# Selecting sixteen of 112 sums instead of sixteen of 256 in a product-key layer

## The chip, the core and the metric

The kernel runs on one core of a Trainium2 chip. Its five engines work side by side and meet in semaphores: TensorE (PE; its weight loads are shown as PEld), VectorE (DVE), ScalarE (ACT), GpSimd (POOL) and SyncE (SP), with 16 DMA engines beside them. The metric is the time of one execution on the device, in microseconds.

## The reference, cut to what matters

One encoder layer is applied to two requests of 256 tokens each (width 2048) with the same weights: attention mixers, gates, an output projection, and then a layer of single-neuron experts that are found by product keys. The change concerns the finding. For each token and each of 8 heads there are two lists of 128 key scores; the sixteen best of either list are added in all 256 pairs, and the sixteen best sums name the experts.

```python
v1, i1 = lax.top_k(s[:, :, 0], PEER_TOPK)
v2, i2 = lax.top_k(s[:, :, 1], PEER_TOPK)
cand = (v1[..., :, None] + v2[..., None, :]).reshape(t, PEER_HEADS, PEER_TOPK * PEER_TOPK)
cv, ci = lax.top_k(cand, PEER_TOPK)
e = (jnp.take_along_axis(i1, ci // PEER_TOPK, axis=-1) * PEER_NKEYS
     + jnp.take_along_axis(i2, ci % PEER_TOPK, axis=-1))
g = jax.nn.softmax(cv, axis=-1)
```

Each of the 128 chosen (head, rank) experts of a token then contributes g * gelu(u_e . h) * v_e, with u_e and v_e rows of two tables of 16384 x 2048. Both lists come sorted, largest first. For a pair (a, b), counted from 0, the (a + 1)(b + 1) pairs that stand no later in both lists are at least as large, itself among them. So a pair with (a + 1)(b + 1) over 16 need not be looked at.

## The kernel before

All work of both requests stands in one program, stage by stage; at the end of a stage each engine drains and the others wait for it (`enter`, `leave`). Request 0 goes through normalising, the combined projection, attention, gates, branches, output and key projection (`pq`), and its selection; then request 1 does the same; then the two tables are used. Weights come from HBM in slabs of 128 x 1024 through a ring of four buffers (`w`), which SP's queue fills: the load of slab g waits until the lo part of slab g - 4 has been made. Each slab is split in two parts: ScalarE writes `w_hi` (L343, or L396 from transposed slabs), VectorE subtracts it and writes `w_lo` (`split_lo` L665, `split_turned` L685), and TensorE multiplies three times (hi by hi, hi by lo, lo by hi).

The experts of the two requests are reached in different ways. For request 0, GpSimd gathers one table row per token for each of the 256 (tile, head, rank) places (L325, four buffers), and VectorE takes the dot product of the row with the token (L675) or adds it up (L680); such a step is a "turn", and the turns are put by hand between VectorE's other work through all of request 1 and after. For request 1, the dot products of all 16384 experts are computed densely: TensorE transposes a slab of the u table (`turn_slab`, L1161, eight transposes) and multiplies it (`dot_slab`, L1174, three times eight products); 32 of the 128 blocks of two slabs are done early, beside request 1's selection (`u_blocks`).

The selection stands in VectorE's program, for each request r and each token tile t of 128 tokens (two tiles). `top16` finds the sixteen best of a list in five steps, each over all lists: MAX8 (L950), FIND_INDEX8 (L951, with a MATCH_VALUE_LOAD in front), MATCH_REPLACE8 (L952), MAX8 (L953), FIND_INDEX8 (L954). It runs over the 16 lists of 128 scores, then the 256 sums `cand` are made (L959), and it runs over the 8 lists of sums. L965 subtracts the largest, after which ScalarE may take the exponential (L605). Then, for each half c of the key, the place in the list of sums is decoded (shift by 4, or mask 15: L973, L975; a cast, L976), compared with 0 to 15 (L977), multiplied by the key indices (L981), and summed (L984). `own.after` makes VectorE wait for its own last instruction. Request 0 then writes the row list `eidx` (L988), which releases GpSimd.

In request 1, `beside` puts work between: one slab's lo part (L685), and behind three of four slabs a turn. `top16` calls it after each half of a step, so that the second selection has four operations between two slabs, ten slabs in all. PSUM holds two transposed slabs: TensorE transposes slab j + 1 before it multiplies slab j, and transposes slab j + 2 only when the lo part of slab j has been made. At the end of a tile (32 slabs) VectorE waits for the exponential, which ScalarE's queue holds behind its work on that tile's last slab.

Of the kernel before, what the change touches and what calls it, by code (L numbers as in the profile page):

```python
# [5 lines left out]
F32 = mybir.dt.float32  # L6
F32R = mybir.dt.float32r
BF16 = mybir.dt.bfloat16
U32 = mybir.dt.uint32
ALU = mybir.AluOpType  # L10
# [3 lines left out]
P = 128  # L14
# [18 lines left out]
ROT = 16  # L33
PH, NKEYS, TOPK = 8, 128, 16
SEL = PH * TOPK
N_ROWS = NT * SEL
HALVES, HB = 2, NKEYS // 2
BODY = 8
# [39 lines left out]
def encoder(nc, x, g_mix_b, g_ffn_b, w_in, gains, w_br_a, w_br_b, w_out, w_pq, sub_keys, u_emb, v_emb,  # L78
# [5 lines left out]
    def at(name, offset, shape, dtype):  # L84
        place[name] = nc.alloc_sbuf_tensor_at(name, [P] + shape, dtype, offset=offset)
        return place[name]
# [14 lines left out]
    stat = at("stat", o, [16], F32); o += 64  # L101
    eidx = at("eidx", o, [NT, SEL], U32); o += 2080
    gsel = [at(f"gsel{r}", o + 1024 * r, [NT, SEL], F32) for r in range(REQ)]; o += 2048
    zeros = at("zeros", o, [CT], BF16); o += 1024
    dots = at("dots", o, [NT, SEL], F32); o += 1024
    coef = at("coef", o, [NT, SEL], F32); o += 1024
    o += 64
    R_HT = o; o += 32768
    R_RAW = o; o += 49152
# [42 lines left out]
    ust = at("ust", R_SPLIT + 19296, [N_UNITS, 8], F32)  # L152

    s = at("s", R_OT, [NT, 2 * PH, NKEYS], F32)
    cand = at("cand", R_RAW + 40960, [PH, TOPK * TOPK], F32)
    eq = at("eq", R_OT + 16384, [PH * TOPK, TOPK], F32)
    topv = at("topv", R_RAW + 32768, [2 * PH, TOPK], F32)
    topi = at("topi", R_RAW + 33792, [2 * PH, TOPK], U32)
# [2 lines left out]
    ci = at("ci", R_RAW + 36352, [PH, TOPK], U32)  # L161
    cpart = at("cpart", R_RAW + 36864, [SEL], U32)
    cpf = at("cpf", R_RAW + 37376, [SEL], F32)
    keys = at("keys", R_RAW + 37888, [2, NT, SEL], F32)
    esum = at("esum", R_RAW + 39936, [SEL], F32)
    gsum = at("gsum", R_RAW + 40448, [PH], F32)
# [45 lines left out]
    phases, g, a = [], 0, 0  # L212
# [41 lines left out]
    def leave(eng, me):  # L254
        eng.drain().then_inc(done[me], 1)  # L255

    block_cm = nc.Block()
    with block_cm as block:
# [57 lines left out]
        def _(pool):  # L316
            for table, emb in enumerate((u_emb, v_emb)):
                for k in range(N_ROWS):
                    n_ = N_ROWS * table + k
                    t, c = k // SEL, k % SEL  # L320
# [335 lines left out]
        def _(dve):  # L656
            own, qk_own = Counter(dve_own), Counter(dve_qk_own)
# [10 lines left out]
            def turn(n_):  # L668

                table, k = n_ // N_ROWS, n_ % N_ROWS  # L670
                t, c = k // SEL, k % SEL
# [77 lines left out]
            for r in range(REQ):  # L749
# [102 lines left out]
                for u in range(N_UNITS):  # L852
# [9 lines left out]
                    else:  # L862
                        own.after(dve, dve.reciprocal(ust[:, u, 6:8], ust[:, u, 4:6]))
                        for t in range(NT):
                            ins = dve.tensor_scalar(prob[:, u % 2, t * TOK:(t + 1) * TOK], prob[:, u % 2, t * TOK:(t + 1) * TOK],
                                                    ust[:, u, 6 + t:7 + t], None, ALU.mult)
# [72 lines left out]
                for t in range(NT):  # L939
                    dve.wait_ge(s_out, 8 * r + 4 * t + 4)  # L940

                    def top16(values, val, idx, m):
# [13 lines left out]
                    top16(lambda k: s[:, t, k, :], lambda k: topv[:, k, :], lambda k: topi[:, k, :], 2 * PH)  # L956
                    own.after(dve, dve.tensor_copy(topf[:, :, :], topi[:, :, :]))
                    pairs_v = topv[:, :, :].rearrange("p (h c) k -> p h c k", c=2)
                    own.after(dve, dve.tensor_tensor(  # L959
                        cand[:, :, :].rearrange("p h (a b) -> p h a b", a=TOPK),  # L960
                        pairs_v[:, :, 0, :].unsqueeze(3).to_broadcast([P, PH, TOPK, TOPK]),
                        pairs_v[:, :, 1, :].unsqueeze(2).to_broadcast([P, PH, TOPK, TOPK]), ALU.add))
                    beside(r, 2)
                    top16(lambda k: cand[:, k, :], lambda k: cv[:, k, :], lambda k: ci[:, k, :], PH)
                    dve.tensor_tensor(gsel[r][:, t, :].rearrange("p (h k) -> p h k", h=PH), cv[:, :, :],  # L965
# [1 line left out]
                    cflat = ci[:, :, :].rearrange("p h k -> p (h k)")  # L967
                    pairs_i = topf[:, :, :].rearrange("p (h c) k -> p h c k", c=2)
                    beside(r)
                    for c in range(2):  # L970

                        if c == 0:
                            own.after(dve, dve.tensor_scalar(cpart[:, :], cflat, 4, None, ALU.logical_shift_right))  # L973
                        else:
                            own.after(dve, dve.tensor_scalar(cpart[:, :], cflat, 15, None, ALU.bitwise_and))  # L975
                        own.after(dve, dve.tensor_copy(cpf[:, :], cpart[:, :]))  # L976
                        own.after(dve, dve.tensor_tensor(eq[:, :, :], cpf[:, :].unsqueeze(2).to_broadcast([P, SEL, TOPK]),  # L977
                                                         iota[:, 0:TOPK].unsqueeze(1).to_broadcast([P, SEL, TOPK]), ALU.is_equal))
                        beside(r, 1)
                        eqh = eq[:, :, :].rearrange("p (h k) a -> p h k a", h=PH)  # L980
                        own.after(dve, dve.tensor_tensor(eqh, eqh, pairs_i[:, :, c, :].unsqueeze(2).to_broadcast([P, PH, TOPK, TOPK]),  # L981
                                                         ALU.mult))
                        beside(r, 2)
                        own.after(dve, dve.tensor_reduce(keys[:, c, t, :], eq[:, :, :], AX.X, ALU.add))  # L984
                        beside(r)
# [14 lines left out]

            assert taken[0] + G_TURNS == N_ROWS
            for h in range(HALVES):
# [55 lines left out]
                for b in range(HB - b0):  # L1058
# [15 lines left out]
                    if h == 0 and b == 20:  # L1074
                        assert took[0] == G_TURNS
                        dve.wait_ge(used, ROWS + N_ROWS)
                        dve.drain().then_inc(dots_done, 1)
# [17 lines left out]
                for t in range(NT):  # L1095
                    for c in range(4):
                        ins = dve.tensor_tensor(total[:, t, c * CT:(c + 1) * CT], ps[:, 4 * t + c, :], total[:, t, c * CT:(c + 1) * CT], ALU.add)
                ins.then_inc(total_done, 1)
                leave(dve, "dve"); n += 1
            assert taken[0] == 2 * N_ROWS  # L1100
            dve.drain().then_inc(acc_done, 1)
# [306 lines left out]
```

## Time and profile before

| what | value |
|---|---|
| time, median of 3 runs | 3956.74 us (3953.98 to 3960.98) |
| profiled execution | 3945.66 us, span 3943.9 us |
| TensorE busy | 3518.9 us, 89% of the span |
| VectorE busy | 3009.7 us, 76% |
| ScalarE, GpSimd busy | 1410.2 us (36%), 676.5 us (17%) |
| moved by DMA | 1100.54 MB, mean 279 GB/s |
| chain that ended last, by engine | TensorE 67%, VectorE 21%, DMA 6%, ScalarE 3% |
| mean granted clock of TensorE | 0.948 |
| selection of request 0 | about 851 to 959 us |
| selection of request 1 | about 1940 to 2234 us |

A busy share is an average over stages that have different limits; the chain of work that ended last is followed back from the last instruction to what released each step. The clock is given as a share of full speed, 2.4 GHz; 0.5 is its lower level, 1.2 GHz. The "idle before" of an instruction is its engine's idle time just ahead of it, and behind the arrow stands what ended it. An instruction's duration reaches into that of the next, so the distance between two starts can be shorter than the first one's duration.

### The profile page before, as it was taken

What the parts mean: (1) busy time and instruction counts of PE and PEld (TensorE: products, weight loads), DVE (VectorE), ACT (ScalarE), POOL (GpSimd) and SP (SyncE); (2) the same over time, 40 slices, a digit from 0 to 9 for tenths busy, and PEclk for the clock granted to TensorE, in tenths of its full rate; (3) what the DMA queues carried; (4) which work ended last, traced back from release to release, by engine and by line L of the source; (5) the groups of instructions that cost most, each with busy time, mean ns of one, the idle gap of its engine ahead of it and who ended that gap; (6) DMA issues with size and microseconds to landing.
All of it is one profiled execution on the core that took longest, in us unless ns stands there. A gap on an engine that the chain in (4) does not pass through costs nothing.

```text
span 3943.9 us, 58745 instructions
## 1 busy us (share of the span) xinstructions
PE 3518.9 (89%) x22556; PEld 3187.3 (81%) x22558; DVE 3009.7 (76%) x3742; ACT 1410.2 (36%) x2027; POOL 676.5 (17%) x516
## 2 busy tenths in 40 slices
PE   8997999861998469988998899999989999999997
PEld 6876998761776359977988899987869999997775
DVE  4664445458898877887799877789878788888887
ACT  4544433431454124333322222234432222224443
POOL 0000000000222532221211111122321111112221
PEclk9999999985999679999999999999999999999999
DMA  6661656531998789998887766699998888889997
GB/s 205 192 181 33 181 176 203 182 123 67 364 351 325 287 289 363 365 349 315 301 304 277 271 257 251 250 342 383 375 359 313 304 317 314 300 316 347 365 362 303
DMA packets 288315, 1100.54 MB, mean 279 GB/s; under 512 B 24848, under 2 KB 25232, under 8 KB 219024
## 3 DMA queue, kind: packets, MB, share of 16 engines
q1 hardware_dynamic: 208640, 528.55, 38.7%
q0 software_dynamic: 73728, 536.90, 36.3%
q10 hardware_dynamic: 5776, 32.80, 2.2%
q8 instruction: 108, 1.77, 0.2%
q14 instruction: 63, 0.52, 0.0%
HBM read 1087.67 MB, written 10.49 MB: 278 GB/s over the span
## 4 chain that ended last, share of the span: by engine, by line
PE 67%; DVE 21%; DMA 6%; ACT 3%; issue 2%; DVEq 0%; ACTq 0%; PEldq 0%; PEld 0%; SPq 0%
PE ps L1130 16%; PE ps L1174 15%; PE ps L1366 13%; PE ps L1126 11%; DVE rows L675 6%; PE ps L1213 5%; PE ps L1161 5%; DVE w_lo L665 3%; DMA w<-v_emb 3%; DVE w_lo L685 2%; ACT w_hi L343 1%; DMA w<-w_out 1%; DMA w<-w_in 1%; DVE acc L680 1%; PE ps L1251 1%
## 5 line engine op out<-in xcount | busy, mean ns | idle before, releaser
L665 DVE TENSOR_TENSOR w_lo<-w,w_hi 128x1024 fp32r<-128x1024 f32 x752 | 918.5, 1224 | 550.1 <-ACT w_hi L343 546.9
L343 ACT ACTIVATE w_hi<-w 128x1024 fp32r<-128x1024 f32 x752 | 796.8, 1061 | 1234.6 <-PE ps L1130 385.0
L325 POOL DMA_INDIRECT rows<-u_emb,eidx x256 | 351.3, 1372 | 2077.1 <-DVE dots L675 1155.9
L680 DVE SCALAR_TENSOR_TENSOR acc<-rows,coef,acc 128x2048 f32<-128x2048 f32 x256 | 600.1, 2344 | 0.1
L675 DVE CUSTOM_DVE_ANT_0 rows<-rows,h 128x2048 f32<-128x2048 f32 x256 | 583.3, 2283 | 1.9 <-ACTq L255 1.9
L325 POOL DMA_INDIRECT rows<-v_emb,eidx x256 | 325.0, 1269 | 1152.1 <-DVE acc L680 1115.9
L396 ACT ACTIVATE w_hi<-ps 128x1024 fp32r<-128x1024 f32 x256 | 262.7, 1027 | 630.6 <-PE ps L1161 614.5
L685 DVE TENSOR_TENSOR w_lo<-ps,w_hi 128x1024 fp32r<-128x1024 f32 x256 | 312.2, 1219 | 197.4 <-ACT w_hi L396 196.5
L1174 PE MATMUL ps<-ht_hi,w_hi 128*128 128x256 f32 x2048 | 324.5, 304 | 6.0 <-ACT w_hi L396 6.0
L1174 PE MATMUL ps<-ht_hi,w_lo 128*128 128x256 f32 x2048 | 290.9, 285 | 32.3 <-DVE w_lo L685 32.2
L1126 PE MATMUL ps<-w_hi,ht_hi 128*128 128x512 f32 x1024 | 280.1, 396 | 23.6 <-ACT w_hi L343 23.4
L1126 PE MATMUL ps<-w_lo,ht_hi 128*128 128x512 f32 x1024 | 278.7, 394 | 21.9 <-DVE w_lo L665 21.9
L1174 PEld LDWEIGHTS ps<-ht_hi,w_lo 128*128 128x128 f32 x2048 | 263.9, 192 | 38.6 <-DVE w_lo L685 38.2
L1174 PE MATMUL ps<-ht_lo,w_hi 128*128 128x256 f32 x2048 | 294.5, 288 | 0.0
L1366 PE MATMUL ps<-w_hi,c_lo 128*128 128x512 f32 x1024 | 283.6, 399 | 6.9 <-DVE c_lo L1088 5.7
L1161 PE MATMUL ps<-ident,w 128*128 128x128 f32 x2048 | 280.4, 283 | 7.4 <-ACTq L255 6.7
L1366 PE MATMUL ps<-w_hi,c_hi 128*128 128x512 f32 x1024 | 277.2, 393 | 9.9 <-ACT c_hi L633 6.0
L1174 PEld LDWEIGHTS ps<-ht_hi,w_hi 128*128 128x128 f32 x2048 | 277.4, 201 | 7.0 <-issue 4.0
L1126 PE MATMUL ps<-w_hi,ht_lo 128*128 128x512 f32 x1024 | 277.7, 394 | 0.0
L1366 PE MATMUL ps<-w_lo,c_hi 128*128 128x512 f32 x1024 | 275.6, 391 | 0.0
L1174 PEld LDWEIGHTS ps<-ht_lo,w_hi 128*128 128x128 f32 x2048 | 273.0, 198 | 0.0
L1161 PEld LDWEIGHTS ps<-ident,w 128*128 128x128 f32 x2048 | 242.8, 147 | 8.3 <-ACTq L255 6.1
(180 smaller groups left out, 4640.2 us busy)
## 6 DMA issues: line engine op xcount, KB each, us to landing
w<-w_in SPq DMA_DIRECT2D x320, 512.0 KB, 3.8
w<-u_emb SPq DMA_DIRECT2D x256, 512.0 KB, 5.9
w<-v_emb SPq DMA_DIRECT2D x256, 512.0 KB, 7.7
w<-w_out SPq DMA_DIRECT2D x64, 512.0 KB, 5.4
w<-w_pq SPq DMA_DIRECT2D x64, 512.0 KB, 6.2
w<-w_br_b SPq DMA_DIRECT2D x32, 512.0 KB, 4.6
w<-w_br_a SPq DMA_DIRECT2D x16, 512.0 KB, 4.6
xin<-x ACTq DMA_DIRECT2D x3, 2048.0 KB, 7.9
```

The costliest lines, as they stand in the source:

```text
L325: pool.indirect_dma_start(rows[:, n_ % ROWS, :], None, emb, bass.IndirectOffsetOnAxis(ap=eidx[:, t, c:c + 1], axis=0)).then_inc(row_in[n_ ...
L343: act.activation(w_hi[:, j % 2, :, :], w[:, j % RING, :, :], ACT.Copy).then_inc(hi_ready, 1)
L396: act.activation(w_hi[:, j % 2, :, :], ps[:, 2 * (j % 2):2 * (j % 2) + 2, :], ACT.Copy).then_inc(hi_ready, 1)
L665: dve.tensor_tensor(w_lo[:, j % 2, :, :], w[:, j % RING, :, :], w_hi[:, j % 2, :, :].bitcast(F32), ALU.subtract).then_inc(lo_ready, 1)
L675: dve.tensor_tensor_reduce(out=row, in0=row, in1=h2[0][:, t, :], scale=1.0, scalar=0.0, op0=ALU.mult, op1=ALU.add, accum_out=dots[:, t, c: ...
L680: dve.scalar_tensor_tensor(acc[:, t, :], row, coef[:, t, c:c + 1], acc[:, t, :], ALU.mult, ALU.add).then_inc(used, 1)
L685: dve.tensor_tensor(w_lo[:, j % 2, :, :], ps[:, 2 * (j % 2):2 * (j % 2) + 2, :], w_hi[:, j % 2, :, :].bitcast(F32), ALU.subtract).then_inc ...
L1126: ins = pe.matmul(ps[:, b0 + t, :], other[:, k, t * P:(t + 1) * P], wt[:, j % 2, kk, :], start=start, stop=stop)
L1130: ins = pe.matmul(ps[:, b0 + q // 2, (q % 2) * TOK:(q % 2 + 1) * TOK], wt[:, j % 2, kk, q * P:(q + 1) * P], other[:, k, :], start=start an ...
L1161: ins = pe.transpose(ps[:, 2 * (j % 2) + k // 4, k % 4 * P:(k % 4 + 1) * P], w[:, j % RING, k // 4, k % 4 * P:(k % 4 + 1) * P], ident[:, :])
L1174: ins = pe.matmul(ps[:, 4 + par, 0:TOK], wt[:, c, k // 4, k % 4 * P:(k % 4 + 1) * P], other[:, 8 * c + k, :], start=(c == 0 and part == 0 ...
L1366: ins = pe.matmul(ps[:, 4 * t + 2 * c + k, :], cf[:, b % 2, t * P:(t + 1) * P], wt[:, j % 2, k, :], start=False, stop=True, skip_group_che ...
```

## The change

The list of sums is cut to 112: the first four of the first list are paired with all sixteen of the second (64 sums), the other twelve with the first four (48 sums). `top16` runs over 112 elements, and its index is decoded in another way: for the first key max(i >> 4, (i >> 2) - 12), for the second (i & 3) plus, where i < 64, (i & 12). The casts and the two shifts (or masks) are made side by side in buffers of twice the width.

```diff
@@ -33,6 +33,9 @@
 ROT = 16
 PH, NKEYS, TOPK = 8, 128, 16
 SEL = PH * TOPK
+FULL, STUB = 4, 4
+N_FULL = FULL * TOPK
+N_CAND = N_FULL + (TOPK - FULL) * STUB
 N_ROWS = NT * SEL
 HALVES, HB = 2, NKEYS // 2
 BODY = 8
@@ -152,7 +155,7 @@
     ust = at("ust", R_SPLIT + 19296, [N_UNITS, 8], F32)
 
     s = at("s", R_OT, [NT, 2 * PH, NKEYS], F32)
-    cand = at("cand", R_RAW + 40960, [PH, TOPK * TOPK], F32)
+    cand = at("cand", R_RAW + 40960, [PH, N_CAND], F32)
     eq = at("eq", R_OT + 16384, [PH * TOPK, TOPK], F32)
     topv = at("topv", R_RAW + 32768, [2 * PH, TOPK], F32)
     topi = at("topi", R_RAW + 33792, [2 * PH, TOPK], U32)
@@ -161,6 +164,8 @@
     ci = at("ci", R_RAW + 36352, [PH, TOPK], U32)
     cpart = at("cpart", R_RAW + 36864, [SEL], U32)
     cpf = at("cpf", R_RAW + 37376, [SEL], F32)
+    cpart2 = at("cpart2", R_RAW + 45056, [2, SEL], U32)
+    cpf2 = at("cpf2", R_RAW + 46080, [2, SEL], F32)
     keys = at("keys", R_RAW + 37888, [2, NT, SEL], F32)
     esum = at("esum", R_RAW + 39936, [SEL], F32)
     gsum = at("gsum", R_RAW + 40448, [PH], F32)
@@ -956,10 +961,12 @@
                     top16(lambda k: s[:, t, k, :], lambda k: topv[:, k, :], lambda k: topi[:, k, :], 2 * PH)
                     own.after(dve, dve.tensor_copy(topf[:, :, :], topi[:, :, :]))
                     pairs_v = topv[:, :, :].rearrange("p (h c) k -> p h c k", c=2)
-                    own.after(dve, dve.tensor_tensor(
-                        cand[:, :, :].rearrange("p h (a b) -> p h a b", a=TOPK),
-                        pairs_v[:, :, 0, :].unsqueeze(3).to_broadcast([P, PH, TOPK, TOPK]),
-                        pairs_v[:, :, 1, :].unsqueeze(2).to_broadcast([P, PH, TOPK, TOPK]), ALU.add))
+                    for a0, na, nb, c0 in ((0, FULL, TOPK, 0), (FULL, TOPK - FULL, STUB, N_FULL)):
+                        ins = dve.tensor_tensor(
+                            cand[:, :, c0:c0 + na * nb].rearrange("p h (a b) -> p h a b", a=na),
+                            pairs_v[:, :, 0, a0:a0 + na].unsqueeze(3).to_broadcast([P, PH, na, nb]),
+                            pairs_v[:, :, 1, 0:nb].unsqueeze(2).to_broadcast([P, PH, na, nb]), ALU.add)
+                    own.after(dve, ins)
                     beside(r, 2)
                     top16(lambda k: cand[:, k, :], lambda k: cv[:, k, :], lambda k: ci[:, k, :], PH)
                     dve.tensor_tensor(gsel[r][:, t, :].rearrange("p (h k) -> p h k", h=PH), cv[:, :, :],
@@ -970,10 +977,18 @@
                     for c in range(2):
 
                         if c == 0:
-                            own.after(dve, dve.tensor_scalar(cpart[:, :], cflat, 4, None, ALU.logical_shift_right))
+                            dve.tensor_scalar(cpart2[:, 0, :], cflat, 4, None, ALU.logical_shift_right)
+                            own.after(dve, dve.tensor_scalar(cpart2[:, 1, :], cflat, 2, None, ALU.logical_shift_right))
+                            own.after(dve, dve.tensor_copy(cpf2[:, :, :], cpart2[:, :, :]))
+                            own.after(dve, dve.scalar_tensor_tensor(cpf[:, :], cpf2[:, 1, :], float(FULL - N_FULL // STUB), cpf2[:, 0, :],
+                                                                    ALU.add, ALU.max))
                         else:
-                            own.after(dve, dve.tensor_scalar(cpart[:, :], cflat, 15, None, ALU.bitwise_and))
-                        own.after(dve, dve.tensor_copy(cpf[:, :], cpart[:, :]))
+                            dve.tensor_scalar(cpart2[:, 0, :], cflat, STUB - 1, None, ALU.bitwise_and)
+                            dve.tensor_scalar(cpart2[:, 1, :], cflat, TOPK - STUB, None, ALU.bitwise_and)
+                            own.after(dve, dve.tensor_copy(cpf[:, :], cflat))
+                            own.after(dve, dve.tensor_copy(cpf2[:, :, :], cpart2[:, :, :]))
+                            own.after(dve, dve.scalar_tensor_tensor(cpf[:, :], cpf[:, :], float(N_FULL), cpf2[:, 1, :], ALU.is_lt, ALU.mult))
+                            own.after(dve, dve.tensor_tensor(cpf[:, :], cpf[:, :], cpf2[:, 0, :], ALU.add))
                         own.after(dve, dve.tensor_tensor(eq[:, :, :], cpf[:, :].unsqueeze(2).to_broadcast([P, SEL, TOPK]),
                                                          iota[:, 0:TOPK].unsqueeze(1).to_broadcast([P, SEL, TOPK]), ALU.is_equal))
                         beside(r, 1)
```

## Rows read from the trace of the kernel before

**Rows 1.** Busy time by stretch: stretch, length, each engine, granted clock, DMA share, GB/s.

```profile
851.10:959.15 108.05, 2.81 (x26) 2.61 (x24) 106.21 (x420) 4.29 (x7) 3.88 (x4) 0.53 0.16 59
...
2000.00:2041.00 41.00, 39.70 (x334) 39.14 (x333) 41.00 (x87) 12.20 (x15) 6.55 (x7) 1.00 0.88 311
...
2581.00:2945.00 364.00, 356.12 (x1538) 285.47 (x1536) 320.49 (x260) 153.81 (x190) 104.93 (x64) 1.00 0.98 373
```

**Rows 2.** Timeline, request 0's second tile: start, us, instruction, idle time before it.

```profile
924.50 0.29 DVE L957 CAST topf<-topi 128x256 f32<-128x256 uint32 x1
924.83 2.29 DVE L959 TENSOR_TENSOR cand<-topv 128x2048 f32<-128x2048 f32 x1
...
942.51 0.29 DVE L965 TENSOR_TENSOR gsel<-cv 128x128 f32<-128x128 f32 x1
942.72 0.22 DVE L973 TENSOR_SCALAR cpart<-ci 128x128 uint32<-128x128 uint32 x1
...
942.97 0.23 DVE L976 CAST cpf<-cpart 128x128 f32<-128x128 uint32 x1
...
968.82 5.72 PE L1153 MATMUL ps<-ident,x 128*128 128x128 f32 x32 [114.91 <-DVE x L738]
```

**Rows 3.** Groups by line, the selection steps: count, busy us, mean ns of one.

```profile
L951 DVE FIND_INDEX8 topi<-topv,s 128x8 uint32<-128x128 f32 x64 | 16.8, 283 | 0.0
...
L952 DVE MATCH_REPLACE8 s<-topv,s 128x128 f32<-128x128 f32 x64 | 16.8, 275 | 0.0
...
L950 DVE MAX8 topv<-s 128x8 f32<-128x128 f32 x64 | 13.0, 276 | 20.0 <-ACT s L595 19.9
...
L951 DVE FIND_INDEX8 ci<-cv,cand 128x8 uint32<-128x256 f32 x32 | 12.8, 420 | 0.0
...
L952 DVE MATCH_REPLACE8 cand<-cv,cand 128x256 f32<-128x256 f32 x32 | 12.7, 411 | 0.0
...
L950 DVE MAX8 cv<-cand 128x8 f32<-128x256 f32 x32 | 11.0, 411 | 0.1
```

**Rows 4.** Timeline, request 0's first tile: runs of MAX8.

```profile
851.10 3.19 DVE L950 MAX8 topv<-s 128x8 f32<-128x128 f32 x16 [11.05 <-ACT s L595]
...
873.12 2.71 DVE L950 MAX8 cv<-cand 128x8 f32<-128x256 f32 x8
```

**Rows 5.** Timeline, request 1's first tile: TensorE, VectorE, ScalarE.

```profile
1995.81 1.22 PE L1174 MATMUL ps<-ht_hi,w_lo 128*128 128x256 f32 x8 [2.06 <-DVE w_lo L685]
...
1996.86 1.87 PE L1161 MATMUL ps<-ident,w 128*128 128x128 f32 x8
...
2000.33 1.20 DVE L685 TENSOR_TENSOR w_lo<-ps,w_hi 128x1024 fp32r<-128x1024 f32 x1
...
2002.19 1.03 PE L1161 MATMUL ps<-ident,w 128*128 128x128 f32 x8
...
2009.67 1.04 PE L1161 MATMUL ps<-ident,w 128*128 128x128 f32 x8
...
2013.42 1.04 PE L1161 MATMUL ps<-ident,w 128*128 128x128 f32 x8
...
2028.35 1.22 PE L1174 MATMUL ps<-ht_hi,w_lo 128*128 128x256 f32 x8 [0.65 <-DVE w_lo L685]
...
2030.48 1.02 ACT L396 ACTIVATE w_hi<-ps 128x1024 fp32r<-128x1024 f32 x1 [3.62 <-PE ps L1161]
...
2034.45 1.20 DVE L685 TENSOR_TENSOR w_lo<-ps,w_hi 128x1024 fp32r<-128x1024 f32 x1
...
2069.03 1.22 PE L1174 MATMUL ps<-ht_hi,w_lo 128*128 128x256 f32 x8 [1.84 <-DVE w_lo L685]
...
2070.08 1.04 PE L1161 MATMUL ps<-ident,w 128*128 128x128 f32 x8
```

**Rows 6.** DMA issues of 2000 to 2041: count, KB each, median us to landing.

```profile
w<-u_emb SPq DMA_DIRECT2D x10, 512.0 KB, 6.0
```

**Rows 7.** Chain that ended last, its longest load: start, us, what.

```profile
3876.03 15.74 DMA w<-v_emb
```

## The prediction, made before the changed kernel was timed

> **What bounds the kernel now.** I read the page's 40 slices first: TensorE is nearly full almost everywhere, and the one hole of TensorE beside a full VectorE is the stretch near 850 to 970 us, the selection of request 0. The busy time by stretch puts numbers on it: from 851.10 to 959.15 VectorE works 106.21 of 108.05 us and TensorE 2.81 [rows 1]. The timeline then shows who waits: TensorE's next work, L1153, begins at 968.82 after 114.91 us of idleness, behind the end of that stretch, a barrier and the normalising of request 1 [rows 2]. So every microsecond that VectorE saves in this selection should come off the total.
>
> Request 1 is another case. Its selection runs between `split_turned` (L685) and row turns (L675), while TensorE works on the U blocks. In 2000 to 2041 VectorE is busy 41.00 of 41.00 us, TensorE 39.70, the DMA engines 0.88 of their time at 311 GB/s [rows 1]. VectorE sets the pace there, with two others close behind; whether a saving passes through has to be worked out slab by slab.
>
> **What the change removes.** The second selection has 40 operations per token tile (8 heads by five steps), and there are four tiles (two requests by two). The groups by line give each operation at 128 and at 256 elements: MAX8 276 and 411 ns, FIND_INDEX8 283 and 420, MATCH_REPLACE8 275 and 411 [rows 3]. That is 135 to 137 ns per 128 elements, 1.06 ns per element. Operations overlap their neighbours, so durations could mislead; the distance of starts does not: sixteen MAX8 at 128 take 3.19 us, eight at 256 take 2.71 [rows 4], which with the last one's duration gives (3.19 - 0.276) / 15 = 0.194 and (2.71 - 0.411) / 7 = 0.328 us, the same difference. From 256 to 112 elements is 144 fewer, so 0.152 us each and 40 x 0.152 = 6.08 us per tile.
>
> The candidate sum falls from 2048 elements to 512 + 384, in two instructions. It takes 2.29 us now [rows 2]. A 128-element sum lasts 0.29 us, and its unwaiting successor starts 0.21 us after it (L965, L973 [rows 2]); at 1.06 ns per element the 512 part costs 0.21 + 0.41 = 0.62, the 384 part 0.29 + 0.27 + 0.03 = 0.59 with the wait behind it. 2.33 - 1.21 = 1.12 us saved per tile.
>
> **What it adds.** First half of the decoding: one more shift, whose successor doesn't wait (0.22 less the overlap of 0.08, so 0.14), a cast of 256 in place of 128 elements (0.29 less 0.23, 0.06), one scalar_tensor_tensor (0.29, as the two-input L965, with 0.03 to the next start, 0.32): 0.52 us. Second half: one more mask (0.14), a cast of the index (0.26, as L973 to L976 start to start, 0.25, and 0.01 of difference), the wider cast (0.06), one scalar_tensor_tensor and one sum (0.32 each): 1.10 us. Together 1.62 per tile [rows 2]. Bounds: 1.0 if none of the added waits costs anything, 1.84 if the unwaiting ones overlap with nothing. I take 1.62, which follows the rows operation by operation. The fused add-and-maximum, the fused compare-and-multiply and the sum whose second operand runs over four elements at a time stand in no row of mine; I price them as the other two-input operations of their size.
>
> Net per tile: 6.08 + 1.12 - 1.62 = 5.58 us, between 5.3 and 6.2.
>
> The row L965 to L973 bears on a rule of the Trainium skill. VectorE: DVE Perf Modes, section "The DRAIN you can't avoid", says that an operation can't start until the pipe in front of it has emptied, and that leaving out the semaphore between two saves nothing. The row disagrees: 0.21 us between starts where the first lasts 0.29, against 0.25 between starts behind a waited 0.22. By the rule the shift and the mask would cost 0.25 each and the first sum 0.73, and the net would be 5.25 us per tile; by the row it is 5.58.
>
> **Request 0: 2 x 5.58 = 11.2 us, all of it on the path.** Nothing covers it: TensorE idles throughout, and ScalarE's exponential needs only `shifted`. What is late next is the load of `gvec`, issued behind the stage's barrier; it moves with it. The first row gathers start earlier and finish in the same hole.
>
> **Request 1.** Two tiles again, but each is tied to TensorE. Between the lo parts of slabs 12 and 20 lie 8 groups of four selection operations: 2000.33 to 2034.45, so 17.06 us per four slabs [rows 5]. With 4 x 0.152 = 0.61 off per slab that becomes 14.6. TensorE needs 3.75 us per slab, 15.0 per four (from the start of one slab's transposes to the next: 2009.67, 2013.42 [rows 5]). The two meet, so I look at VectorE's lead: how long w_hi has been ready when its lo part starts. For slab 20 it is 2034.45 - 2031.50 = 2.95 us now [rows 5]. VectorE will come earlier by 1.12 (the sum) and nine groups of 0.61: 6.6 us. TensorE will come earlier too: by 1.12 where it waits for slab 10's lo part (2.06 us), by 0.65 where it waits at 2028.35, and by 1.6 us of low clock. That last one: behind the wait of 2.06 us the eight transposes at 1996.86 take 1.87 us, against 1.04 at 2.4 GHz, and the next ones start after 5.33 us instead of 3.75; behind the wait of 1.84 us they take 1.04 [rows 5], so that behind one of 0.9 I expect no fall. 2.95 - 6.6 + 3.4 = -0.3: at its tightest place VectorE waits some 0.3 us for TensorE, and in the index loop behind it, where VectorE's operations are 2.3 us long, it is the late one again. If the clock still falls there, the wait is 1.9. I take 0.3 per tile.
>
> The added decoding sits in front of L977, before a lo part for which TensorE already waits: 1.84 us at 2069.03 [rows 5]. That wait grows by up to 1.1 + 0.5, to about 3.4 us, and I count one more fall of the clock: 1.6 us of TensorE, most of which the later waits of the same loop take up, 0.5 left at the tile's end, where VectorE waits for ScalarE's exponential, behind TensorE's last slab.
>
> Request 1: 2 x (5.58 - 0.3) - 0.5 = 10.1 us.
>
> **Sum.** 11.2 + 10.1 = 21.3 us. The profiled execution took 3945.66 us (its span 3943.9 and 1.8 around it), so its like would take 3924.4. The median of the runs shown is 3956.74, 11.1 above the profiled one; on that footing 3956.7 - 21.3 = 3935.4 us.
>
> **Rivals.**
> *TensorE or the loads keep request 1 where it is.* Then only request 0 gains: 3956.7 - 11.2 = 3945.5. For it: TensorE at 97% and the DMA engines at 0.88 in that stretch; shortened by 5.5 of 41 us the same bytes want 359 GB/s. Against it: the V stage moves 373 GB/s [rows 1], so the rate is there, and a slab's load is issued when the lo part of the fourth slab before is done, some three slabs or 11 us ahead of its transposes, and the median landing time is 6.0 us [rows 6]. Partial forms of it lie between 3935 and 3945.
> *The change doesn't do what it says:* the selection operations cost at 112 elements what they do at 128. Then 16 x 1.06 ns x 160 operations = 2.7 us are missing: 3938. The rows have only these two widths, and nothing in them speaks for a step.
> *The low clock stays through the rest of the index loop.* After the longer wait, slabs 28 to 31 of each tile run at 1.2 GHz, some 7 us each instead of 3.75: 13 us per tile, less 2 of waits, and nearly the whole gain is gone: 3957. The fall at 1996.86 was over at 2002.19, where the transposes take 1.03 us again [rows 5]; that speaks against it. TensorE: Matmul & The Clock Gate of the Trainium skill, Part 1, calls the low level the default, released by activity; 1996.86 agrees that a wait brings it, and no row here has a wait of 3.4 us with slabs behind it.
> *Slower than before: loads come too late.* At the higher rate each slab of request 1's second selections waits for its w. The longest load on the chain that ended last, in a V stage, took 15.74 us [rows 7]. 22 slabs are concerned; to eat 21.3 us and 8 more each has to lose 1.3 us on the pace forecast, 3.75 + 1.3 = 5.1 us per slab, 20 us per four loads in flight. Behind each load come the transposes (1.0), w_hi (1.0) and the lo part (1.2 [rows 5]), so it would have to take some 17 us. At 15.74 each the time would be 3956; beyond that point it is slower, and nothing on that chain takes so long.
>
> **How the numbers follow.** Forecast 0.76; request 1 not gaining 0.12; the 128-element price 0.07; long low clock 0.03; late loads 0.02. The range: unit costs give 3932 (6.2 per tile in all four) to 3939.5 (5.3, with 1.9 us of waiting in request 1); the runs shown differ by 4 us from their median, which makes 3929 at the lower end, and the upper goes to 3944, most of the way to the first rival. About 0.2%, 8 us, is what a measurement of this kernel can tell from no change; faster by that is below 3948.8, where the forecast and the first two rivals lie. Faster 0.93, same 0.05, slower 0.02.
>
> **What would show it.** MAX8, FIND_INDEX8 and MATCH_REPLACE8 at 112 elements near 258 to 266 ns; two sums near 0.7 and 0.55 us; VectorE's 108 us in request 0 down to about 97, and L1153's idle time to 104; between lo parts of slabs 12 and 20 in request 1 some 30 us instead of 34.12, with waits of VectorE on w_hi of a few tenths; TensorE waiting over 3 us once in each second index loop. It is wrong if VectorE idles there for over 2 us per tile, if TensorE waits for w, or if an added operation takes more than 0.4 us.

## The result, and the profile after

The changed kernel took 3928.41 us (median of six executions, 3919.06 to 3933.07), the kernel before beside it 3957.89 (six, 3953.98 to 3960.98): a ratio of 0.9924, 95% interval 0.9910 to 0.9937. That is 29.5 us less, where 21.3 were forecast, and 0.6 us below the low end of the range. The profiled execution took 3926.25 us (span 3924.4). Both selections came out nearly as worked out; the question was where the other 8 us came from.

The groups by line of the changed kernel (count, busy us, mean ns, idle before) answer to [rows 3]:

```profile
L956 DVE FIND_INDEX8 ci<-cv,cand 128x8 uint32<-128x112 f32 x32 | 8.0, 268 | 0.0
...
L957 DVE MATCH_REPLACE8 cand<-cv,cand 128x112 f32<-128x112 f32 x32 | 7.9, 259 | 0.0
...
L955 DVE MAX8 cv<-cand 128x8 f32<-128x112 f32 x32 | 6.2, 261 | 0.1
```

All three lie within 2 ns of the forecast 258 to 266 and of the straight line through 128 and 256 elements. The starts agree: eight MAX8 now take 1.51 us (the row at 872.94 below), so their distance is (1.51 - 0.261) / 7 = 0.178 us against 0.328 in [rows 4]: 0.150 less each, where 0.152 was forecast.

The timeline of request 0's first tile (start, us, instruction) shows the candidate sums and the decoding:

```profile
871.75 1.16 DVE L965 TENSOR_TENSOR cand<-topv 128x512 f32<-128x512 f32 x2
872.94 1.51 DVE L955 MAX8 cv<-cand 128x8 f32<-128x112 f32 x8
...
882.50 0.22 DVE L980 TENSOR_SCALAR cpart<-ci 128x128 uint32<-128x128 uint32 x1
882.63 0.22 DVE L981 TENSOR_SCALAR cpart<-ci 128x128 uint32<-128x128 uint32 x1
882.89 0.29 DVE L982 CAST cpf<-cpart 128x256 f32<-128x256 uint32 x1
883.22 0.29 DVE L983 SCALAR_TENSOR_TENSOR cpf<-cpf 128x128 f32<-128x128 f32 x1
883.54 2.29 DVE L992 TENSOR_TENSOR eq<-cpf,iota 128x2048 f32<-128x2048 f32 x1
...
890.51 0.23 DVE L986 TENSOR_SCALAR cpart<-ci 128x128 uint32<-128x128 uint32 x1
890.66 0.22 DVE L987 TENSOR_SCALAR cpart<-ci 128x128 uint32<-128x128 uint32 x1
890.79 0.22 DVE L988 CAST cpf<-ci 128x128 f32<-128x128 uint32 x1
891.04 0.29 DVE L989 CAST cpf<-cpart 128x256 f32<-128x256 uint32 x1
891.37 0.29 DVE L990 SCALAR_TENSOR_TENSOR cpf<-cpf,cpf 128x128 f32<-128x128 f32 x1
891.70 0.29 DVE L991 TENSOR_TENSOR cpf<-cpf,cpf 128x128 f32<-128x128 f32 x1
892.03 2.29 DVE L992 TENSOR_TENSOR eq<-cpf,iota 128x2048 f32<-128x2048 f32 x1
```

The two sums and the step to the next operation take 872.94 - 871.75 = 1.19 us (forecast 1.21). The first decoding takes 883.54 - 882.50 = 1.04, the second 892.03 - 890.51 = 1.52. The same stretches of the kernel before, from the shift or mask (L973, L975) to the comparison (L977), in the timeline of its first tile:

```profile
888.69 0.22 DVE L973 TENSOR_SCALAR cpart<-ci 128x128 uint32<-128x128 uint32 x1
...
889.20 2.29 DVE L977 TENSOR_TENSOR eq<-cpf,iota 128x2048 f32<-128x2048 f32 x1
...
896.17 0.23 DVE L975 TENSOR_SCALAR cpart<-ci 128x128 uint32<-128x128 uint32 x1
...
896.70 2.29 DVE L977 TENSOR_TENSOR eq<-cpf,iota 128x2048 f32<-128x2048 f32 x1
```

They took 0.51 and 0.53. That is 1.52 us added, forecast 1.62. No added operation is over 0.29.

In the busy time by stretch of the changed kernel (the columns of [rows 1]), the first row is the selection of request 0; the second lies in that of request 1:

```profile
852.05:948.84 96.79, 2.80 (x26) 2.61 (x24) 94.77 (x434) 4.29 (x7) 3.88 (x4) 0.54 0.17 65
1986.00:2017.00 31.00, 31.00 (x268) 31.00 (x266) 31.00 (x77) 9.76 (x12) 5.62 (x6) 1.00 0.96 348
```

The stretch of 108.05 us became 96.79, 11.26 less. TensorE's next work waits as much less, in the timeline of the changed kernel:

```profile
958.53 1.73 PE L1168 MATMUL ps<-ident,x 128*128 128x128 f32 x7 [103.67 <-DVE x L743]
```

103.67 for 114.91 [rows 2]: 11.24 us, and 11.2 were forecast. In request 1 VectorE and TensorE are now both busy all the time, and the DMA engines 0.96 of it at 348 GB/s. The timeline there, first tile, lo parts of slabs 12 and 20 and TensorE's waits for lo parts:

```profile
1982.37 1.22 PE L1189 MATMUL ps<-ht_hi,w_lo 128*128 128x256 f32 x8 [0.92 <-DVE w_lo L690]
1983.43 1.04 PE L1176 MATMUL ps<-ident,w 128*128 128x128 f32 x8
...
1986.29 1.20 DVE L690 TENSOR_TENSOR w_lo<-ps,w_hi 128x1024 fp32r<-128x1024 f32 x1
...
2015.62 1.20 DVE L690 TENSOR_TENSOR w_lo<-ps,w_hi 128x1024 fp32r<-128x1024 f32 x1
...
2051.10 2.08 PE L1189 MATMUL ps<-ht_hi,w_lo 128*128 128x256 f32 x8 [3.18 <-DVE w_lo L690]
2052.98 1.72 PE L1176 MATMUL ps<-ident,w 128*128 128x128 f32 x8
...
2057.40 1.03 PE L1176 MATMUL ps<-ident,w 128*128 128x128 f32 x8
...
2070.87 0.29 DVE L1008 TENSOR_REDUCE gsum<-gsel 128x8 f32<-128x128 f32 x1 [4.02 <-ACT gsel L610]
```

The eight slabs take 29.33 us instead of 34.12 (forecast: some 30). The wait of 2.06 [rows 5] is 0.92, and the transposes behind it take 1.04: no fall of the clock, as forecast. In the index loop, the stretch of VectorE's comparisons, products and sums of 2.3 us, TensorE waits 3.18 us once (forecast about 3.4); the clock falls there (granted 0.51 from 2051.10 to 2054.45, the transposes take 1.72 us) and is back at 2.4 GHz with the next transposes (1.03). At the tile's end VectorE waits 4.02 us for the exponential; in the timeline of the kernel before it was 3.75:

```profile
2088.53 0.29 DVE L993 TENSOR_REDUCE gsum<-gsel 128x8 f32<-128x128 f32 x1 [3.75 <-ACT gsel L605]
```

One sign is missing: VectorE's wait of 0.3 us for w_hi. In this profile there is none in the tile, but it is close: slab 20's lo part starts at 2015.62, 0.15 us after its w_hi is done (2015.47), where the kernel before had 2.95.

Stage by stage (us, read from the timelines between marks that are the same in every kernel, each the first or the last work of one line) the profiles of several kernels stand like this. "Between" are request 1's stages ahead of its selection; what stands ahead of request 0's selection and the last 13 us are left out. n1 is the kernel before once more, n2 and p2 the changed one:

```
                      request 0   between    request 1   U half 0  V half 0  U half 1  V half 1  span
                      selection              selection
before                   127.8     968.2       291.9      346.5     361.7     608.0     380.6   3943.9
n1 (before again)        128.7     972.7       291.9      346.5     370.1     610.6     369.8   3950.3
after                    116.6     966.2       280.9      347.1     369.2     609.7     374.7   3924.4
n2 (after again)         116.3     971.9       282.1      349.0     365.7     607.8     374.8   3926.9
p2 (after again)         116.5     966.3       280.9      347.0     365.3     607.7     371.5   3917.4
n3 (request 0 only)      116.4     966.1       292.4      347.2     365.1     608.4     369.7   3923.8
n4 (request 1 only)      128.6     968.7       282.0      346.5     366.4     611.0     373.6   3936.9
```

With the change request 0's selection is 11.2 to 12.4 us shorter and request 1's 9.8 to 11.5 (11.0 between the first and the third line), and each repeats within 1.2 us. Other stages scatter more: between the first two lines, two executions of the same kernel, the V stages differ by 8 and 11 us in opposite directions, and the stages between by 4.5. From the first line to the third the selections give 22.2 us and the spans differ by 19.5, so everything else together took 2.7 us more, not less.

### The profile page after: what moved, and what is told of

Read it like the earlier page. It is cut to its first block, busy times and chain, and to the rows that moved or that the text cites. A ratio compares the mean times of both kernels' runs of the same rounds, so it can differ in the third digit from the quotient of the medians.

```text
span 3924.4 us, 58773 instructions
## 1 busy us (share of the span) xinstructions
PE 3515.7 (90%) x22556; PEld 3183.2 (81%) x22558; DVE 2985.5 (76%) x3770; ACT 1409.8 (36%) x2027; POOL 676.1 (17%) x516
## 4 chain that ended last, share of the span: by engine, by line
PE 68%; DVE 19%; DMA 6%; ACT 3%; issue 2%; DVEq 0%; ACTq 0%; PEldq 0%; PEld 0%; SPq 0%
PE ps L1145 16%; PE ps L1189 15%; PE ps L1141 13%; PE ps L1381 12%; DVE rows L680 6%; PE ps L1228 5%; PE ps L1176 5%; DMA w<-v_emb 3%; DVE w_lo L670 3%; DVE w_lo L690 2%; ACT w_hi L348 1%; DMA w<-w_out 1%; DVE acc L685 1%; PE ps L1266 1%; DMA w<-w_in 1%
## 5 line engine op out<-in xcount | busy, mean ns | idle before, releaser
L1141 PE MATMUL ps<-w_lo,ht_hi 128*128 128x512 f32 x1024 | 279.6, 395 | 22.1 <-DVE w_lo L670 21.8
```

What stands on the lines that cost most here:

```text
L1141: ins = pe.matmul(ps[:, b0 + t, :], other[:, k, t * P:(t + 1) * P], wt[:, j % 2, kk, :], start=start, stop=stop)
```

## Experiments

Each set of kernels ran beside fresh executions of the kernel before. Before any of them two theories stood: the change is worth its two selections, some 22 us, and the other 7 of the 29.5 are scatter (A); or those 7 us are lasting, because something in the changed kernel shortens later stages too (B). B has two forms: the later stages gain because they begin earlier, or they gain whenever they begin.

**The two kernels again, and each half of the change.** n1 is the kernel before without an edit, n2 the changed kernel without one. n3 and n4 have the change in one request only (n3 as shown, n4 with `r == 1`); where `new` is false, the decoding is that of the kernel before:

```diff
...
+                    new = r == 0
+                    cand = cand_new if new else cand_old
-                    for a0, na, nb, c0 in ((0, FULL, TOPK, 0), (FULL, TOPK - FULL, STUB, N_FULL)):
+                    for a0, na, nb, c0 in ((0, FULL, TOPK, 0), (FULL, TOPK - FULL, STUB, N_FULL)) if new else ((0, TOPK, TOPK, 0),):
...
-                        if c == 0:
+                        if not new:
...
+                        elif c == 0:
```

Expected of n1:

> The kernel before, unchanged, timed against itself. Both theories: within 0.1% of before (some 4 us). Its profile is a second look at how long each stage takes: theory B needs the V stages of before to be longer here than in the first profile (361.7 us for the first, 393.3 us from the end of the second u half to the end), theory A only says that they scatter by some 7 us from one execution to the next.

Of n2:

> The change, unchanged, timed again. Theory A (the selections alone: 11.2 us in request 0, 11.0 in request 1, as the two profiles show stage by stage; the rest of the 29.5 us between the medians is scatter of the stages that wait for loads): 21 to 24 us less than before, ratio 0.994 to 0.9947. Theory B (the earlier selections also shorten a later stage, for good): 28 to 31 us less, ratio 0.992 to 0.993.

Of n3:

> Only request 0 selects from 112 sums, request 1 as before. Theory A: 11 us less than before, ratio 0.9972, and L1153's idle time near 104 us as in the whole change. Theory B: 11 us and whatever part of the extra 7 us hangs on request 0's earlier end, so 13 to 18 us less. If TensorE limited request 1's selection (the rival that it gains nothing there), the whole change would be no faster than this one.

Of n4:

> Only request 1 selects from 112 sums, request 0 as before. Theory A: 10 to 11 us less than before, ratio 0.9973. Theory B: 10 to 11 us and the other part of the extra 7 us. Under theory A the two single parts add up to the whole, 22 us; under B their sum and the whole may differ, and one of them is over 13 us.

Measured, beside 29 executions of the kernel before (median 3948.2, 3938.51 to 3962.23): n1 3950.10, ratio 1.0000 (0.9987 to 1.0012). n2 3924.24, ratio 0.9940 (0.9924 to 0.9956), 24 us less. n3 3941.73, ratio 0.9977 (0.9964 to 0.9991). n4 3938.74, ratio 0.9978 (0.9966 to 0.9990). The halves give 6.5 and 9.5 us by medians, 10.5 and 9.1 by means; from the stage lengths above 11.4 and 9.9. All fit within the intervals, 5 to 6 us wide to either side; so the totals of this set do not part A from B. The stage lengths speak for A: n1's two V stages are together 2.4 us shorter than in the first profile of the kernel before, where B needed them longer, and n3's L1177 (L1153 of the kernel before) waits 103.69 us as in the whole change. The rival "TensorE keeps request 1 where it is" would have made n2 no faster than n3; it is 17 us faster. The set also shows that the executions of one kernel lie up to 24 us apart.

In n2 the lead that I had forecast to run out did so, with late loads in front of it (timeline, request 1's first tile, TensorE and VectorE):

```profile
2003.81 1.09 PE L1176 MATMUL ps<-ident,w 128*128 128x128 f32 x8 [0.62 <-DMA w<-u_emb]
2006.00 1.22 DVE L690 TENSOR_TENSOR w_lo<-ps,w_hi 128x1024 fp32r<-128x1024 f32 x1 [0.21 <-ACT w_hi L401]
...
2011.83 1.09 PE L1176 MATMUL ps<-ident,w 128*128 128x128 f32 x8 [0.31 <-DMA w<-u_emb]
...
2021.51 1.23 DVE L690 TENSOR_TENSOR w_lo<-ps,w_hi 128x1024 fp32r<-128x1024 f32 x1 [0.88 <-ACT w_hi L401]
```

TensorE waits for w, a sign that I had named as proving me wrong; it does, by 0.9 us in one profile of three of the changed kernel, and request 1's selection is then 282.1 instead of 280.9.

n4's selection of request 1 is 282.0 by another way. Its timeline, first tile, has the same wait of 3.18 us, no late load, and a longer fall of the clock (granted 0.50 from 2065.58 to 2071.30), and VectorE's wait at the tile's end is 1.1 us longer than in the changed kernel's profile (5.10 for 4.02):

```profile
2065.58 2.08 PE L1198 MATMUL ps<-ht_hi,w_lo 128*128 128x256 f32 x8 [3.18 <-DVE w_lo L691]
2067.46 1.91 PE L1185 MATMUL ps<-ident,w 128*128 128x128 f32 x8
...
2086.44 0.29 DVE L1017 TENSOR_REDUCE gsum<-gsel 128x8 f32<-128x128 f32 x1 [5.10 <-ACT gsel L611]
```

**The changed kernel with its time given back.** This tries B's second form, in which the 7 us hang on the change's operations and not on when later stages start: p1 adds 9.5 needless maxima of 2.3 us in front of the end of request 0's selection, about what the whole change saves, so that request 1's selection ends when it did before:

```diff
                         dve.wait_ge(listed, t + 1)
+                        if t == 1:
+                            for m in range(9):
+                                own.after(dve, dve.tensor_tensor(eq[:, :, :], eq[:, :, :], eq[:, :, :], ALU.max))
+                            own.after(dve, dve.tensor_tensor(eq[:, 0:64, :], eq[:, 0:64, :], eq[:, 0:64, :], ALU.max))
```

> The change, with nine and a half extra whole-tile operations (2.3 us each, 22 us, on data that nothing needs any more) on VectorE at the end of request 0's selection, so that request 1's selection ends when it did before the change. Theory A (what the selections save is all): 22 us more than the change, so the time of before, ratio 0.999 to 1.001. Theory B (something in the changed kernel shortens later stages by some 7 us, whatever the start): some 7 us less than before, ratio 0.998.

Measured: 3950.12, ratio 1.0003 (0.9993 to 1.0013) against 17 executions of the kernel before (median 3949.14). Its request 0 selection is 139.4 us, request 1's 281.0. By the selections it should be 139.4 - 127.8 - (291.9 - 281.0) = 0.7 us slower than the kernel before, a ratio of 1.0002; with 7 us of a lasting extra it would be 0.9984, outside the interval. B's second form falls. The first form this run can't try, since the later stages start here when they did in the kernel before; against it stand the repeats of the changed kernel (n2, p2), taken together at the end.

**The changed kernel once more** (p2, no edit):

> The change, unchanged, timed a third time, beside the padded one. Theory A: 20 to 25 us less than before (0.9937 to 0.995). Theory B: 28 to 31 us less (0.992 to 0.993). In the profile: the two selections 11.9 and 10 to 11 us shorter than in any run of before, and the waits of ScalarE for loads of w as scattered as before (v_emb 168 to 207 us so far).

Measured: 3924.85, ratio 0.9946 (0.9931 to 0.9960): 24.3 us less by medians, as A has it, and B's 0.992 to 0.993 lie just outside. Request 0's selection is 116.5, request 1's 280.9, and ScalarE's waits for v_emb are 181.5 us, all about as expected.

**A still shorter list.** p3 searches the first 64 sums only, and so leaves 48 of the 112 out of the selection, with everything else as in the changed kernel. It asks whether request 1 still follows VectorE:

```diff
-                    top16(lambda k: cand[:, k, :], lambda k: cv[:, k, :], lambda k: ci[:, k, :], PH)
+                    top16(lambda k: cand[:, k, 0:N_FULL], lambda k: cv[:, k, :], lambda k: ci[:, k, :], PH)
```

> The second selection over the first 64 sums alone (the 48 sums of the twelve other rows are left out of it). Request 0, where VectorE works alone: 40 operations x 48 elements x 1.05 ns = 2.0 us per tile, 4.0 us less than the change. Request 1: if TensorE has become the bound of the second selection (its transposes 3.74 us apart there), VectorE only waits for it: 0 to 1 us less, with over 1 us of waits of VectorE for w_hi per tile; the rival, that VectorE still is the bound, gives 4.0 us less there as well.

Measured: 3922.38, ratio 0.9933 (0.9915 to 0.9951). The total can't tell 4 us, the stages can: request 0's selection is 112.6, 3.9 less than p2's 116.5, where 80 operations x 48 elements x 1.06 ns make 4.1. Request 1's is 281.1, p2's 280.9: nothing. The timeline of p3's request 1, first tile, shows why:

```profile
1996.94 1.23 DVE L690 TENSOR_TENSOR w_lo<-ps,w_hi 128x1024 fp32r<-128x1024 f32 x1 [0.37 <-ACT w_hi L401]
...
2011.91 1.23 DVE L690 TENSOR_TENSOR w_lo<-ps,w_hi 128x1024 fp32r<-128x1024 f32 x1 [1.14 <-ACT w_hi L401]
```

VectorE's lead over w_hi is gone and TensorE sets the pace. The changed kernel stands just at the meeting point, (2015.62 - 1986.29) / 8 = 3.67 us per slab of VectorE against 3.75 of TensorE [rows 5]. The rival "TensorE keeps request 1 where it is" is real; it begins behind this change, not within it. Its other half, that the loads keep request 1 there, is out: without the row gathers (q2 below) request 1's selection takes 280.9 us just the same.

**The longer wait in the index loop.** p4 computes both decodings before the loop, into a buffer of their own (`cpfs`), so that no added work sits in front of the lo part for which TensorE waits:

```diff
...
+                    own.after(dve, dve.tensor_copy(cpfs[:, 1, :], cflat))
...
                     beside(r)
                     for c in range(2):
...
-                        own.after(dve, dve.tensor_tensor(eq[:, :, :], cpf[:, :].unsqueeze(2).to_broadcast([P, SEL, TOPK]),
+                        own.after(dve, dve.tensor_tensor(eq[:, :, :], cpfs[:, c, :].unsqueeze(2).to_broadcast([P, SEL, TOPK]),
```

> The change, with both halves decoded ahead of the index loop (one more buffer, two waits fewer). My reading: in request 1 the wait of 3.18 us in the second index loop falls below 2 us, the clock of TensorE stays at 2.4 GHz behind it, and some 0.5 us per tile come back, so request 1's selection 0.5 to 1.5 us shorter, request 0's 0.1 to 0.4 us shorter. Rival: the low clock behind that wait is hidden altogether; then request 1's selection stays within 0.3 us.

Measured: 3925.70, ratio 0.9944 (0.9923 to 0.9965); no difference from the changed kernel that the runs can show. The two waits fewer that were expected are not in the edit: p4 waits as often for its own last instruction, its decoding takes 2.56 us where the changed kernel's takes 1.04 + 1.52, and request 0's selection is 116.5. TensorE's waits in the index loop, from p4's timeline, against 0.17 and 3.18 in the changed kernel's:

```profile
2030.84 1.22 PE L1188 MATMUL ps<-ht_hi,w_lo 128*128 128x256 f32 x8 [1.61 <-DVE w_lo L691]
...
2048.98 1.22 PE L1188 MATMUL ps<-ht_hi,w_lo 128*128 128x256 f32 x8 [1.67 <-DVE w_lo L691]
```

Behind neither does the clock fall. Request 1's selection is 280.6 for 280.9, so the 0.5 to 1.5 us that I expected did not come back; the rival, that the fall behind the wait of 3.18 is hidden, holds against this profile of the changed kernel. It does not hold everywhere. What a fall is worth can be read at the first tile's end, in VectorE's wait for the exponential: 3.74 in p4, 3.85 to 4.10 in the three profiles of the changed kernel and in p1, and 5.10 in n4. And the same wait need not bring a fall at all; in p3's timeline, first tile, the clock stays at 2.4 GHz (granted 1.00), and the wait at the tile's end is 3.75:

```profile
2047.22 1.22 PE L1189 MATMUL ps<-ht_hi,w_lo 128*128 128x256 f32 x8 [3.18 <-DVE w_lo L690]
2048.28 1.04 PE L1176 MATMUL ps<-ident,w 128*128 128x128 f32 x8
```

So a fall cost between 0.1 and 1.4 us here, and how much of it comes through I can't say beforehand.

**Without the row gathers.** The V stages scatter by some 10 us, and in them row gathers run beside the weight loads. q1 is the kernel before, q2 the changed one, without the 512 gathers: the rows are zero, so request 0's experts are left out, with everything else as it was.

```diff
-                    pool.indirect_dma_start(rows[:, n_ % ROWS, :], None, emb,
-                                            bass.IndirectOffsetOnAxis(ap=eidx[:, t, c:c + 1], axis=0)).then_inc(row_in[n_ % ROWS], 16)
+                    pool.sem_inc(row_in[n_ % ROWS], 16)
...
-            dve.sem_inc(used, ROWS)
+            dve.memset(rows[:, :, :], 0.0).then_inc(used, ROWS)
```

> The kernel before without the 512 gathers of table rows (GpSimd only signals; the row buffers hold zeros, so request 0's experts are left out of its output); all of VectorE's turns stay. My reading of the scatter: it comes from loads of w that run beside the gathers. Then ScalarE's waits for v_emb fall from 168 to 207 us to under 40 us, request 1's projections, the V stages and the time become shorter (some 150 us in all), and the timed executions lie within 5 us of each other instead of 20. Rival: the scatter comes from the loads or the chip alone; then the executions still lie 15 to 20 us apart.

> The change, without the gathers in the same way. Theory A: 21 to 23 us less than q1_nogather (request 0's selection 11.2, request 1's 10 to 11), now with a small uncertainty if the scatter goes with the gathers. Theory B, already unlikely: 28 us or more less.

Measured, against 11 executions of the kernel before (median 3949.31): q1 3912.46, ratio 0.9906 (0.9888 to 0.9924); q2 3884.66, ratio 0.9840 (0.9819 to 0.9860). ScalarE's waits over the whole run before it splits a slab (us, times, longest), in the kernel before for loads of v_emb and for TensorE in the V stages, and in q1 for TensorE (L342 and L1365 are L343 and L1366 of the kernel before):

```profile
ACT w_hi L343 <- DMA w<-v_emb: 190.8, 86, 5.5
...
ACT w_hi L343 <- PE ps L1366: 227.9, 166, 3.0
```

```profile
ACT w_hi L342 <- PE ps L1365: 387.9, 252, 2.6
```

In q1 no wait for v_emb is left: the gathers do make the loads late. Yet 190.8 us of waits gone is worth 37 in the total; I had expected some 150, and missed. The rows say where the others went: ScalarE now waits 160.0 us longer for TensorE in the same place. Read so, only 30.8 us of its waits for loads were more than it would have waited anyway. The V stages show the same: 352.4 and 359.3 us, 9.3 and 21.3 shorter than in the kernel before, together 30.6. Request 1's stages ahead of its selection are 12.2 shorter (956.0).

The executions of q1 lie 11 us apart, those of the kernel before 18 in the same set; I had expected 5, the rival 15 to 20. The stage lengths say more than the totals. In q1 and q2, two profiles without gathers, the stages between take 956.0 and 957.0 us and the V stages 352.4 and 352.8, 359.3 and 360.5. In ten profiles with gathers the stages between take 963.8 to 974.1 and the two V stages together 734.8 to 743.9. So the scatter of these stages seems to go with the gathers; two profiles are too few to call it shown.

Between q1 and q2 the medians differ by 27.8 us, the means by 25.8 (give or take 4.5), the two profiles' spans by 22.6. The totals leave both theories standing; the selections give 10.8 (127.8 to 117.0) and 11.3 (292.2 to 280.9), 22.1 together, as A has it.

## Why the prediction was right, and where it was wrong

**What bounds request 0, and its 11.2 us: right.** VectorE alone sets it; 11.26 measured in its stretch, 11.24 in TensorE's wait.

**The prices: right.** Selection operations 0.150 us less for 0.152; candidate sums 1.19 for 1.21; decoding +1.52 for +1.62. Net per tile 40 x 0.150 + (2.33 - 1.19) - 1.52 = 5.62, forecast 5.58. The price "as the other two-input operations of their size" for three forms that the trace before did not have was right: 0.29 for the two fused ones, and for the third the two candidate sums together, 1.19 for 1.21. The unwaiting shift and masks start 0.13 to 0.15 us ahead of their successors, although they last 0.22. The rule of the Trainium skill (VectorE: DVE Perf Modes, section "The DRAIN you can't avoid"), by which the prediction had them cost 0.25 each, is not what these rows show. The same section also says "A next op that is not held starts earlier", with which these starts agree; the prediction left that sentence out, and its 5.25 us rests on the rule without it.

**Request 1: right in kind, 0.9 us too little.** 11.0 for 10.1. The lead of VectorE at slab 20, worked out as -0.3, was 0.15 in the profile first compared and did not run out in two of three (worth 0.6 in two tiles), and 0.27 was left at the first tile's end (4.02 for 3.75) and nothing at the second's, where I counted 0.5. The reasoning on the clock was weaker than this result. I read from a wait of 2.06 us with a fall and one of 1.84 without that the length of the wait tells. The kernel before itself speaks against that: in its timeline of request 1's second tile the wait that is 2.06 in the first tile brings no fall.

```profile
2141.12 1.22 PE L1174 MATMUL ps<-ht_hi,w_lo 128*128 128x256 f32 x8 [2.05 <-DVE w_lo L685]
2142.18 1.04 PE L1161 MATMUL ps<-ident,w 128*128 128x128 f32 x8
```

So the 1.6 us of low clock stood in one tile of the two. The lead did not hang on it: in the second tile TensorE waits for VectorE instead (0.92 us at 2161.39, where the first tile has no wait), and the lead at slab 20 is 2.94 us before and 0.15 after, as in the first.

**The rivals.** That 112 elements cost what 128 do, and that the clock stays low through the loop, are out by the rows above. Late loads exist (n2), at 1 us and not 21. TensorE as the limit is what p3 meets.

**The step that failed** is the last of the sum: "The median of the runs shown is 3956.74, 11.1 above the profiled one; on that footing 3956.7 - 21.3 = 3935.4 us", and with it the range's lower end, "the runs shown differ by 4 us from their median, which makes 3929". Three executions were taken for the kernel's time and their spread for its scatter. (The lower end is also 1 us off in the prediction's own terms: 3932 - 4 is 3928; 3929 follows only with the 2.8 us by which the lowest of the three lies under the median.) All 75 executions of the kernel before, in four sets, have a median of 3949.3 us, a standard deviation of 6.1 and reach from 3938.5 to 3962.2; the profiled one, 3945.66, lay nearer to the middle than the median of the three did. The first set (six executions, mean 3957.7) is the highest of the four; the others' means are 3948.6, 3949.3 and 3951.2. With 3949.3 as its footing the same sum gives 3928.0, on the profiled footing 3924.4; the 17 executions of the changed kernel have a median of 3925.1. So the 29.5 us of the first comparison are some 22 of selection (11.2 and 11.0 between the two profiles first compared) and a first set of the kernel before that stood 8 us high. The means of 75 and 17 executions differ by 24.1, give or take 2.5, and without the first sets by 24.3, give or take 2.8: the 2 us beyond the selections can't be told from nothing, and B's 28 to 31 are outside. That is what speaks against B's first form; a lasting gain of up to some 4 us is not ruled out.

Open: why the first set was high. Its mean is 8.5 us above that of the 69 others, more than six executions that scatter by 6 would give by chance as a rule; the later sets ran on three different chips, and that of the first is not on record, so chip and occasion can't be parted. Open too is where the 11 us between executions without gathers come from.

## What to carry to other kernels

A change of a few us in one stage is best measured by that stage's own length in two or three profiles, which repeated within about 1 us here while the whole time scattered by 6; and before a range is set, ask how far executions lie from each other, of which three say little. If the profiled execution stands 11 us from the median of three, that distance is itself a row on the scatter: set the sum on a middle between them and let the range hold both. Where two engines meet within a few per cent, work out the meeting point: this change reached it and was paid nearly in full, the next 4 us of the same kind were paid in request 0 and not at all in request 1.

## What the runs showed of the hardware that I had not expected

- The 512 gathers cost the total only 37 us, though 190.8 us of ScalarE's waits for loads vanish with them: 160.0 come back as waits for TensorE.
- The length of TensorE's wait did not settle whether the clock falls. Waits of 3.18 us brought transposes of 1.72 us (changed kernel) and 1.91 (n4), and of 1.04, no fall, in p3; one of 2.06 brought 1.87 in the first tile of the kernel before, one of 2.05 in its second 1.04. Behind 1.61 and 1.67 (p4) there was no fall. What a fall cost ran from 0.1 us to 1.4.
- Two executions of one kernel on one core, without any row gather in them, still lie up to 11 us apart (3906.58 to 3917.63).
